# Gate and up products with both token halves as one 512-column operand

## The diff under test

For each chunk of the contraction the upper part of the weights now meets `xh` and `xl` in one matmul of 512 columns, which lie in one tensor `xhl`; its two halves land in the two halves of a PSUM bank. The lower part of the weights meets `xh` in a matmul of 256 columns, added to the first half. So gate and up each take a bank of their own, two banks of each in turn, and their two halves have to be added afterwards: ScalarE copies the second half out of PSUM, VectorE adds the first to it. Silu then reads the joined gate sum; VectorE multiplies; ScalarE makes `gh` with a copy, which VectorE did before. The 48 modulation operations of a layer, two per unit from unit 1 on before, are spread otherwise: one per unit, two in every third unit but the first, and 20 in the first six pieces of the output stage; three of the six reductions on TensorE now lie in the gate stage, not four.

```diff
-ADA_LOAD = {2 * m + 4: m for m in range(12)}
-ADA_GU = {4 * n + 6: n for n in range(4)}
-ADA_DN = {1: 4, 5: 5}
+ADA_OPS = [0] + [1 + (i % 3 == 0) for i in range(1, 22)] + [4, 4, 4, 3, 3, 2]
+ADA_AT = [i for i, n in enumerate(ADA_OPS) for _ in range(n)]
+ADA_LOAD = {ADA_AT[4 * m - 5] + 6 if m > 1 else 2 * m + 4: m for m in range(12)}
+ADA_GU = {8: 0, 14: 1, 19: 2}
+ADA_DN = {2: 3, 4: 4, 7: 5}
...
-            put(("gu", L, i), 4 + i % 4, "dve")
+            for v in range(2):
+                put(("gu", L, i, v), 4 + 2 * (i % 2) + v, "dve")
...
-        xh = sb("xh", [P, KC, S], F32R)
-        xl = sb("xl", [P, KC, S], F32R)
+        xhl = sb("xhl", [P, 2, KC, S], F32R)
+        xh, xl = xhl[:, 0], xhl[:, 1]
...
-                    bank = claim(("gu", L, i))
                     for v in range(2):
-                        o = ps[:, bank, v * S:(v + 1) * S]
+                        bank = claim(("gu", L, i, v))
                         for k in range(KC):
...
-                            mm(o, a[:, v, k, :], xh[:, k, :], start=k == 0, stop=False)
-                            mm(o, a[:, v, k, :], xl[:, k, :], start=False, stop=False)
-                            ins = mm(o, b[:, v, k, :], xh[:, k, :], start=False, stop=k == KC - 1)
-                    fill(ins, ("gu", L, i))
+                            if k == KC - 1:
+                                mm(ps[:, bank, 0:S], b[:, v, k, :], xh[:, k, :], start=False, stop=False)
+                            ins = mm(ps[:, bank, :].rearrange("p (c n) -> p c n", c=2), a[:, v, k, :], xhl[:, :, k, :], start=k == 0, stop=k == KC - 1)
+                            if k < KC - 1:
+                                mm(ps[:, bank, 0:S], b[:, v, k, :], xh[:, k, :], start=False, stop=False)
+                        fill(ins, ("gu", L, i, v))
...
+            def crossed(L, i, v):
+
+                key = ("gu", L, i, v)
+                wait_full(act, key)
+                me.go(activation((gsilu, gated)[v][:, i % 4, :], ps[:, U.bank[key], S:2 * S], ACT.Copy), cross_ready)
+
             def gates(L):
                 for i in range(NGU):
+                    crossed(L, i, 0)
+                    wait_done(act, ("gu", L, i, 0))
+                    me.go(activation(gsilu[:, i % 4, :], gsilu[:, i % 4, :], ACT.Silu), silu_ready)
+                    crossed(L, i, 1)
                     feed(split, ("gu", L, i), ("gu", "dn"))
-                    key = ("gu", L, i)
-                    wait_full(act, key)
-                    me.go(activation(gsilu[:, i % 4, :], ps[:, U.bank[key], 0:S], ACT.Silu), silu_ready)
+                    act.wait_ge(product_ready, NGU * L + i + 1)
+                    me.go(activation(gh[:, i, :], gated[:, i % 4, :], ACT.Copy), upper_ready)
...
+            def modulations(L, at_item):
+
+                for o in range(len(ADA_AT)):
+                    if ADA_AT[o] == at_item:
+                        modulation(L, o // 2, o % 2)
...
             def ffn(L):
                 for i in range(NGU):
-                    feed(split, ("gu", L, i), ("gu", "dn"))
-                    key = ("gu", L, i)
-                    dve.wait_ge(silu_ready, NGU * L + i + 1)
-                    g = gated[:, i % 4, :]
-                    me.empty(V.tensor_tensor(g, gsilu[:, i % 4, :], ps[:, U.bank[key], S:2 * S], ALU.mult), key)
...
-                    me.go(V.tensor_copy(gh[:, i, :], g))
...
-                    me.go(V.tensor_tensor(gl[:, i, :], g, gh[:, i, :].bitcast(F32), ALU.subtract), gated_ready)
                     if L < 2 and i - 2 in ADA_GU:
                         ada(ADA_Q[L][ADA_GU[i - 2]])
+                    for v, o in enumerate((gsilu[:, i % 4, :], gated[:, i % 4, :])):
+                        key = ("gu", L, i, v)
+                        dve.wait_ge(cross_ready, 2 * (NGU * L + i) + v + 1)
+                        me.empty(V.tensor_tensor(o, ps[:, U.bank[key], 0:S], o, ALU.add), key)
+                    me.settle()
+                    dve.wait_ge(silu_ready, NGU * L + i + 1)
+                    me.go(V.tensor_tensor(gated[:, i % 4, :], gsilu[:, i % 4, :], gated[:, i % 4, :], ALU.mult), product_ready)
+                    if L < 2:
+                        modulations(L, i)
+                    feed(split, ("gu", L, i), ("gu", "dn"))
+                    dve.wait_ge(upper_ready, NGU * L + i + 1)
+                    me.go(V.tensor_tensor(gl[:, i, :], gated[:, i % 4, :], gh[:, i, :].bitcast(F32), ALU.subtract), gated_ready)
                 for i in range(FC // 2 - NW):
                     feed(split, ("dn", L, i), "dn")
-                    if L < 2 and NGU - 1 + i < 24:
-                        modulation(L, NGU - 1 + i, 0)
-                        modulation(L, NGU - 1 + i, 1)
-                    if L < 2 and i == 4:
-                        ada(ADA_Q[L][4])
+                    if L < 2:
+                        modulations(L, NGU + i)
+                    if L < 2 and i in (3, 5):
+                        ada(ADA_Q[L][3 + (i == 5)])
```

More of the change, by code:

```diff
@@ L419, in ffn @@
         if L < 2:
-            put(("ada", ADA_Q[L][4]), 6, "dve")
-            put(("ada", ADA_Q[L][5]), 7, "dve")
+            for n in range(3):
+                put(("ada", ADA_Q[L][3 + n]), 5 + n, "dve")
         product_turned("d", L, "xT" if L < 2 else None, L + 1, "act" if L == 1 else "dve")
@@ L575, in released @@
     if k == "gu":
-        return ("full", item)
+        return ("full", (*item, 1))
     if k == "wo" and item[2] == KC // 2 - 1:
@@ L730, in program @@
         landed = [sem(f"landed{i}") for i in range(NRAW)]
-        wh_ready, wl_ready, cols_ready, silu_ready, gated_ready = (
-            sem(n) for n in ("wh_ready", "wl_ready", "cols_ready", "silu_ready", "gated_ready"))
+        wh_ready, wl_ready, cols_ready, silu_ready, cross_ready, product_ready, upper_ready, gated_ready = (
+            sem(n) for n in ("wh_ready", "wl_ready", "cols_ready", "silu_ready", "cross_ready", "product_ready", "upper_ready", "gated_ready"))
         s_cst, s_const, s_vec, s_bias_out, s_bias_in, s_out = (sem(n) for n in ("s_cst", "s_const", "s_vec", "s_bias_out", "s_bias_in", "s_out"))
```

## What the kernel has to compute

```python
# layers 0 and 1
ffn = (jax.nn.silu(h @ w_gate) * (h @ w_up)) @ w_down     # 1024 -> 2816 -> 1024
# layer 2
gate, up = jnp.split(h @ w_gate_up, 2, axis=-1)
ffn = (jax.nn.silu(gate) * up) @ w_down
# layer 2's modulation, from c alone
mod = (jax.nn.silu(c) @ w_ada + b_ada)                    # 1024 -> 6144
```

## Where the time went without the edit

| | before |
|---|---|
| median of 3 runs | 1105.29 us |
| profiled execution, its own time | 1109.17 us |
| its span | 1107.4 us |
| PE busy | 1016.8 us (92%) |
| PEld busy | 911.3 us (82%) |
| DVE busy | 673.4 us (61%) |
| ACT busy | 445.8 us (40%) |
| gate stage of layer 0, 174.0 to 307.6 us | PE busy 132.77, DVE 97.11, ACT 49.86 us; DMA busy share 0.89 |
| gate stage of layer 2, 912.0 to 1041.4 us | PE busy 128.55, DVE 76.40, ACT 49.98 us; DMA busy share 0.63 |
| chain that ended last, matmuls of lines 1037, 1038 and 1039 | 11% of the span each |

### Its profile

One profiled execution on the slowest core, in us unless ns is written; L12 is line 12 of the kernel. 1 busy time (PEld: TensorE's weight loads), 2 busy tenths in 40 slices (PEclk: granted clock), 3 DMA queues, 4 the chain that ended last, 5 costly groups with the idle time before them and its releaser, 6 DMA issues.

```text
span 1107.4 us, 16049 instructions
## 1 busy us (share of the span) xinstructions
PE 1016.8 (92%) x6560; PEld 911.3 (82%) x6560; DVE 673.4 (61%) x1204; ACT 445.8 (40%) x699; POOL 48.0 (4%) x70
## 2 busy tenths in 40 slices
PE   6999887999999899986999999969998859999997
PEld 5877667999988798764999998859776649999986
DVE  3656456777764665546677775557677455556543
ACT  3445423333332345533433333345456354333332
POOL 5100000000000110001000000010000000000000
PEclk9999998999999999998999999989999989999999
DMA  8643028989755454303999885365331027666551
GB/s 275 227 144 114 1 55 237 278 258 275 267 204 169 143 185 139 115 1 89 281 281 263 258 277 188 119 181 173 115 115 39 1 76 190 182 178 178 188 190 38
DMA packets 191705, 185.09 MB, mean 167 GB/s; under 512 B 7130, under 2 KB 161013, under 8 KB 191632
## 3 DMA queue, kind: packets, MB, share of 16 engines
q1 hardware_dynamic: 188576, 175.85, 51.7%
q0 software_dynamic: 2768, 7.87, 2.4%
q10 hardware_dynamic: 288, 0.33, 0.1%
HBM read 182.97 MB, written 1.06 MB: 166 GB/s over the span
## 4 chain that ended last, share of the span: by engine, by line
PE 78%; DVE 12%; ACT 5%; issue 2%; DMA 1%; POOL 1%; SPq 0%; DVEq 0%; POOLq 0%; ACTq 0%
PE ps L996 15%; PE ps L1037 11%; PE ps L1038 11%; PE ps L1039 11%; PE ps L1368 5%; PE ps L974 4%; PE ps L976 4%; PE ps L975 4%; DVE wl L1735 3%; PE ps L1083 2%; ACT wh L1490 2%; PE ps L1105 1%; ACT probs L1514 1%; DMA raw<-in_w_in 1%; DVE probs L1948 1%
## 5 line engine op out<-in xcount | busy, mean ns | idle before, releaser
L1735 DVE TENSOR_TENSOR wl<-raw,wh 128x2048 fp32r<-128x2048 f32 (+5 forms) x147 | 319.7, 2177 | 213.3 <-ACT wh L1490 213.2
L1490 ACT ACTIVATE wh<-raw 128x2048 fp32r<-128x2048 f32 (+5 forms) x147 | 268.2, 1824 | 438.6 <-PE ps L1039 246.8
L1037 PE MATMUL ps<-xh,wh 128*128 128x256 f32 x1056 | 302.8, 287 | 3.3 <-DVE xl L1753 2.0
L1038 PE MATMUL ps<-xl,wh 128*128 128x256 f32 x1056 | 301.6, 286 | 0.0
L1039 PE MATMUL ps<-xh,wl 128*128 128x256 f32 x1056 | 301.4, 285 | 0.0
L1037 PEld LDWEIGHTS ps<-xh,wh 128*128 128x128 f32 x1056 | 205.7, 195 | 4.4 <-issue 4.4
L1038 PEld LDWEIGHTS ps<-xl,wh 128*128 128x128 f32 x1056 | 205.7, 195 | 0.0
L1039 PEld LDWEIGHTS ps<-xh,wl 128*128 128x128 f32 x1056 | 205.6, 195 | 0.0
L974 PE MATMUL ps<-wh,xh 128*128 128x384 f32 (+5 forms) x268 | 99.4, 371 | 14.7 <-DVE wl L1735 9.0
L975 PE MATMUL ps<-wl,xh 128*128 128x384 f32 (+5 forms) x268 | 93.2, 348 | 0.0
L976 PE MATMUL ps<-wh,xl 128*128 128x384 f32 (+5 forms) x268 | 93.1, 347 | 0.0
(11 more groups left out here) (265 smaller groups left out, 1204.0 us busy)
## 6 DMA issues: line engine op xcount, KB each, us to landing
raw<-in_w_down SPq DMA_DIRECT2D x33, 1024.0 KB, 5.0
adaw<-in_w_ada SPq DMA_DIRECT2D x24, 1024.0 KB, 7.1
raw<-in_w_gate SPq DMA_DIRECT2D x44, 512.0 KB, 4.4
raw<-in_w_up SPq DMA_DIRECT2D x44, 512.0 KB, 5.7
raw<-in_w_gate_up SPq DMA_DIRECT2D x44, 512.0 KB, 5.1
raw<-in_w_in SPq DMA_DIRECT2D x12, 768.0 KB, 4.6
raw<-in_w_in SPq DMA_DIRECT2D x8, 1024.0 KB, 5.2
raw<-in_w_o SPq DMA_DIRECT2D x8, 1024.0 KB, 5.0
```

The source lines that it names most:

```text
L1037: mm(o, a[:, v, k, :], xh[:, k, :], start=k == 0, stop=False)
L1038: mm(o, a[:, v, k, :], xl[:, k, :], start=False, stop=False)
L1490: me.go(activation(wh[:, m % NW, 0:n], raw[:, ITEM[item] % NRAW, 0:n], ACT.Copy), wh_ready)
L1735: me.go(V.tensor_tensor(wl[:, m % NW, 0:n], raw[:, ITEM[item] % NRAW, 0:n], wh[:, m % NW, 0:n].bitcast(F32), ALU.subtract), wl_ready)
```

## Forecast, written ahead of the run

The prediction took TensorE to bound the kernel where the change acts, in the gate stages. From 1105.3 us it took 13.7 us for the faster chunks and added 1.6 us for leftover waits: 1093.2 us, between 1089.5 and 1101.

## Timing with the edit

Faster: a run takes 0.88% less time than it did.

The changed kernel took 1096.61 us (median of 4 runs, 1096.49 to 1098.81) beside 1105.88 us for the kernel before (1104.9 to 1106.61): a ratio of 0.9912, 95% interval 0.989 to 0.9933, or 9.3 us less. The profiled execution took 1098.81 us with a span of 1097.0 us (before 1109.17 and 1107.4).

A forecast was written before the change was run, and what follows sets the result against it.

The forecast's parts named there:

- TensorE bounds the gate stage: Gate stages: TensorE is busy nearly throughout and the chain of waits runs through its matmuls, so its savings shorten the kernel.
- A chunk falls to 0.347 us and saves 13 ns: Gate stages: two matmuls instead of three take 0.12 + 0.227 us, not 0.36; 1056 chunks save about 13.7 us.
- The ring of ScalarE and VectorE: Gate stages: mutual waits per unit sum to 5.77 us against TensorE's 5.55; two modulation operations add some 0.4 us.
- the split pieces held in reserve: Gate stages: three split weight pieces absorb about the ring's lag of some 5 to 7 us in 22 units.
- leftover waits: Whole kernel: an allowance for remaining waits, called a little over 1 us, entered as 1.6 us added to the time.
- The strongest way to slower: Gate stages: handovers lengthen the ring to 6.4 us, TensorE waits for weights, about 1120 us; chance of slower 0.08.

## Afterwards

### Why the prediction was right, and which term was mis-sized

**The outcome and its cause.** Forecast were 1093.2 us, 1089.5 to 1101; measured were 1096.61 us beside 1105.88 before. The main cause is TensorE's pace: one matmul of 512 columns in place of two of 256 that use the same weights, with the columns unchanged. A chunk of the contraction fell from 0.36 to 0.3525 us, 1056 x 7.5 ns = 7.9 us. The run that shows it cut the wide matmul in two again and left everything else of the change in place: 1106.88 us, a ratio to before of 1.0 (0.9991 to 1.001), with the chunk back at 0.36 us and the three gate stages 8.17 us longer. Each matmul that was removed also had a weight load of its own; what the load and what the matmul gave was not parted.

**TensorE bounds the gate stage: right.** It was busy for 128.97 of 128.97 us of layer 0's gate stage after the change, and what its chunks gave back came off the stages: 7.9 us by the pace, 8.17 us by the lengths of the three gate stages with and without the wide matmul.

**A chunk falls to 0.347 us and saves 13 ns: mis-sized.** This is the step that failed. I took the 0.227 us of a 512-column matmul from the output stage, where all matmuls have that width, and the 0.12 us of a 256-column one from a stage of those alone, and added them: 13.7 us in all. In alternation the two together take 0.3525 us; the term was worth 7.9 us. With the eight 256-column matmuls of a half issued together, same matmuls and same sums, a chunk took 0.349 us and the kernel 1093.66 us; with the 512 columns lying in one run it stayed at 1096.61 us. So the order of the widths costs time, the split operand does not. The cost does not sit at the changes of width themselves: in the grouped order the first five 512-column matmuls behind narrow ones started 0.232 us apart and the last three 0.227 us, and in the alternation each 512-column matmul held up the next one for 0.235 us. By what means is open: with the order of the widths the order of the weight pieces changed too.

The Trainium skill, page "TensorE: Matmul & The Clock Gate", section "Back-to-back issue gap", gives the distance of isolated matmuls at the higher clock as the columns at 2.4 GHz plus about 2.5 ns. The trace, which has streams of weight loads and matmuls, agrees in form, not in size: 0.12 and 0.227 us are 13 to 14 ns above 256 and 512 columns at that clock. By this figure of the Trainium skill a matmul less per chunk would have been an estimated 1056 x 2.5 ns = 2.6 us; the measured 7.9 us decide.

**The ring of ScalarE and VectorE lags, but the split pieces held in reserve absorb it: right, and cheaper than priced.** This is VectorE's timeline in three successive units, the last with two modulation operations:

```profile
274.17 0.42 DVE L1829 TENSOR_TENSOR scratch<-ps,scratch 128x256 f32<-128x256 f32 x1 [0.76 <-ACT scratch L1675]
274.62 0.42 DVE L1832 TENSOR_TENSOR scratch<-scratch 128x256 f32<-128x256 f32 x1
274.97 0.75 DVE L1819 SCALAR_TENSOR_TENSOR adasum<-adaw,cact,adasum 128x512 f32<-128x512 f32 x1
275.97 2.29 DVE L1748 TENSOR_TENSOR wl<-raw,wh 128x2048 fp32r<-128x2048 f32 x1 [0.26 <-ACT wh L1494]
278.18 0.42 DVE L1837 TENSOR_TENSOR gl<-scratch,gh 128x256 fp32r<-128x256 f32 x1
278.52 0.42 DVE L1829 TENSOR_TENSOR scratch<-ps,scratch 128x256 f32<-128x256 f32 x1
...
281.50 2.29 DVE L1748 TENSOR_TENSOR wl<-raw,wh 128x2048 fp32r<-128x2048 f32 x1 [0.26 <-ACT wh L1494]
...
286.02 1.53 DVE L1819 SCALAR_TENSOR_TENSOR adasum<-adaw,cact,adasum 128x512 f32<-128x512 f32 x2
287.47 2.28 DVE L1748 TENSOR_TENSOR wl<-raw,wh 128x2048 fp32r<-128x2048 f32 x1
```

The ring of a unit (sum of gate, silu, copy of up, `wh`, `wl`, `gl`) turns in 281.50 - 275.97 = 5.53 us with one modulation operation and in 5.97 us with two, not in the 5.77 and some 6.2 us of the forecast, because an operation starts while the last is still in its row (278.18 before 275.97 + 2.29). That is about TensorE's 5.64 us, and in all three layers no matmul of a gate or output stage waits for weights. The 1.6 us that I took off for leftover waits did not occur. The strongest way to slower, handovers that lengthen the ring to 6.4 us, is refuted by these rows.

**The moved modulation work: about nothing.** The kernel before waited 0.84 us ahead of the output stage of layers 0 and 1, for VectorE's copy of the last sum in the gate stage, as its first matmul of layer 0's output stage shows:

```profile
307.66 0.50 PE L996 MATMUL ps<-wh,gh 128*128 128x512 f32 x1 [0.84 <-DVE modv L1728]
```

The gate window of before, 174.0 to 307.6 us, thus ends in this wait and holds no matmul of the output stage. The wait is gone after the change. I did not price it. The third reduction made each of these output stages 0.8 us longer, and the gate stage has one less. The run with the wide matmul cut in two has all of this and has stages of 580.16 us in sum, against 581.75 before: 1.6 us less in the trace, which its measured time (1106.88 us) does not show. The new spread alone, in the kernel before, took 1107.33 us (ratio 1.0007, 0.9993 to 1.002).

**The sum.** Expected were 13.7 us less 1.6; it became 7.9 us of pace and 2 x 0.84 = 1.7 us of waits that are gone, of 9.83 us in the six stages and 9.3 us in the measured medians. That the sum came within 3.4 us is in part luck: 5.8 us too much for the pace stood against 1.6 us for leftover waits that did not occur and 1.7 us that were not priced. By the measured times alone the width has the whole gain, by the stages 8.2 of 9.83 us; the difference lies outside the stages, and its cause is open.

### What to carry to other kernels

Where TensorE bounds a stage, two matmuls of 256 columns with the same weights are worth joining into one of 512 even if the columns stay the same: here 7.5 ns for each one removed at the higher clock, at the price of a copy and a sum per result on engines that had room. Take the pace of a width from a sequence like the new one: paces measured in runs of one width added up to 13 ns of gain where the alternation gave 7.5; and issuing matmuls of one width together brought another 3 us here (1093.66 against 1096.61 us). Check an added ring between two engines by its turn in starts, not by the sum of its durations, and against the reserve of buffers between it and TensorE.

### What the runs showed of the hardware

- At a granted clock of 1.00, long runs of one width keep an even pace (0.12 us for 256 columns, 0.227 us for 512), but a sequence that alternates between 512 and 256 takes 0.3525 us for a pair, 5 to 6 ns more than the sum. Grouped by eights it is 0.349 us: the first five of eight 512-column matmuls start 0.232 us apart, the last three 0.227 us.
- At a granted clock of 0.50 a matmul of 512 and one of 256 columns take 0.64 us together, the same as three of 256: there joining gains nothing.
- One 512-column operand in two runs of 256 columns, which lie apart, is read as fast as one run (1096.61 us with either layout, gate stages equal to 0.2 us).
- Three matmuls of 256 columns on two halves of a bank go at the same 0.12 us as three on one half: with the wide matmul cut in two the kernel took 1106.88 us, against 1106.31 us for the kernel before on the same chip.
